# The end of an mLSTM layer: norm sums on another engine, gating before the norm, and two tiles projected one after the other

**Trace summary.** One profiled execution on the slowest core, in us unless ns is written; L12 is line 12 of the kernel. 1 busy time (PEld: TensorE's weight loads), 2 busy tenths in 40 slices (PEclk: granted clock), 3 DMA queues, 4 the chain that ended last, 5 costly groups with the idle time before them and its releaser, 6 DMA issues.

```text
span 1177.9 us, 14048 instructions
## 1 busy us (share of the span) xinstructions
PE 1056.8 (90%) x5369; PEld 548.6 (47%) x5369; DVE 492.6 (42%) x945; ACT 257.6 (22%) x531; POOL 206.9 (18%) x219
## 2 busy tenths in 40 slices
PE   3899989788998999999999598999858889989897
PEld 2346446444454454444454443445633555544442
DVE  2256569564034322222231769433852624322125
ACT  2123123475123000000011433114420211100001
POOL 0201023000110543133111000100001244441000
PEclk9999999999999999999999899899959789999999
DMA  9553239900619599999998952224338689999993
GB/s 342 176 199 142 71 134 326 379 20 8 278 46 384 182 380 420 417 419 416 368 424 309 344 177 71 72 72 150 137 151 324 278 323 417 409 415 418 426 416 122
DMA packets 72639, 311.00 MB, mean 264 GB/s; under 512 B 9772, under 2 KB 12008, under 8 KB 55147
## 3 DMA queue, kind: packets, MB, share of 16 engines
q1 hardware_dynamic: 61915, 291.07, 62.9%
q0 software_dynamic: 9776, 15.59, 3.9%
q10 hardware_dynamic: 864, 3.15, 0.7%
HBM read 306.83 MB, written 16.65 MB: 275 GB/s over the span
## 4 chain that ended last, share of the span: by engine, by line
PE 73%; DVE 11%; DMA 8%; ACT 4%; issue 2%; SPq 0%; POOL 0%; DVEq 0%; ACTq 0%
PE psum L2265 11%; PE psum L2268 9%; PE psum L1341 7%; DMA ring<-in_moe_w 7%; PE psum L700 6%; PE psum L2304 6%; PE psum L2299 5%; PE psum L1463 5%; PE psum L423 4%; PE psum L1476 2%; PE psum L631 2%; PE psum L1983 1%; PE psum L1010 1%; PE psum L692 1%; DMA ring<-in_w_mod 1%
## 5 line engine op out<-in xcount | busy, mean ns | idle before, releaser
L2426 POOL DMA_INDIRECT arena<-hdram,idxl x116 | 116.7, 1006 | 246.2 <-DVE arena L2367 154.0
L2380 DVE TENSOR_TENSOR arena<-arena,psum 128x512 f32<-128x512 f32 x32 | 22.0, 688 | 263.2 <-PE psum L2265 135.5
L1463 PE MATMUL psum<-arena,ring 128*128 128x512 f32 (+1 forms) x256 | 100.6, 550 | 1.3 <-ACT arena L555 1.3
L1341 PE MATMUL psum<-ring,arena 128*128 128x512 f32 x192 | 85.0, 603 | 1.5 <-ACT arena L1322 1.5
L2340 ACT ACTIVATE arena<-psum 128x512 f32<-128x512 f32 x32 | 19.1, 597 | 288.4 <-PE psum L2299 172.0
L2265 PE MATMUL psum<-arena 128*64 128x256 f32 x672 | 78.4, 391 | 2.3 <-issue 2.3
L1463 PEld LDWEIGHTS psum<-arena,ring 128*128 128x128 f32 x256 | 48.8, 194 | 47.2 <-issue 44.0
L2265 PE MATMUL psum<-ring,arena 128*64 128x256 f32 x608 | 68.6, 380 | 2.3 <-DMA ring<-in_moe_w 1.6
L2268 PE MATMUL psum<-arena 128*128 128x512 f32 x160 | 69.8, 593 | 0.8 <-DMA arena<-in_moe_w 0.8
L700 PE MATMUL psum<-ring,arena 128*128 128x512 f32 (+1 forms) x192 | 69.0, 522 | 0.0
L1375 POOL TENSOR_TENSOR wide<-wide,arena 128x512 f32<-128x512 f32 x12 | 15.2, 1265 | 305.6 <-DVE arena L1355 305.6
(11 more groups left out here) (427 smaller groups left out, 1487.5 us busy)
## 6 DMA issues: line engine op xcount, KB each, us to landing
ring<-in_moe_w SPq DMA_DIRECT2D x46, 2048.0 KB, 17.3
arena<-in_moe_w SPq DMA_DIRECT2D x45, 2048.0 KB, 17.2
ring<-in_w_mod SPq DMA_DIRECT2D x24, 2048.0 KB, 8.8
ring<-in_od_w_in SPq DMA_DIRECT2D x6, 2048.0 KB, 11.4
wide<-in_moe_w SPq DMA_DIRECT2D x5, 2048.0 KB, 28.7
ring<-in_ev_w_in SPq DMA_DIRECT2D x3, 2048.0 KB, 16.7
arena<-ydram SPq DMA_DIRECT2D x6, 1024.0 KB, 7.2
ring<-in_ev_w_out SPq DMA_DIRECT2D x2, 2048.0 KB, 9.4
```

The lines of the kernel that those rows point to most:

```text
L1341: mm = pe.matmul(bank(out_bank(n)), catT[:, k, P * t:P * t + P], w[:, k, :], start=k == 0, stop=k == KD - 1)
L1463: mm = pe.matmul(bank(bk, tok.stop - tok.start), w[:, k, P * (b % 4):P * (b % 4) + P], hT[:, k, tok], start=k == 0, stop=k == KD - 1)
L2426: pool.indirect_dma_start(xq[e % NX][:, 256 * g:256 * g + 256], None, xrows(l), bass.IndirectOffsetOnAxis(ap=idxl[:, g, e:e + 1], axis=0), ...
```

**Timings so far.**

- time, median of 3: 1181.76 us (1177.32 to 1182.02)
- profiled execution, time / span: 1179.53 us / 1177.9 us
- busy, TensorE (PE): 1056.8 us, 90%
- busy, VectorE (DVE): 492.6 us, 42%
- busy, ScalarE (ACT): 257.6 us, 22%
- HBM traffic over the span: 275 GB/s
- chain that ended last: PE, DVE, DMA, ACT: 73%, 11%, 8%, 4%

**Reference program.**

```python
def odd_mixer(...):
    ...
    h_l = 0.0
    for d in range(2):                       # forward and backward scan
        ...
        yl, _ = mlstm_scan(f(ql), f(kl), f(vl), ..., sc)
        h_l = h_l + f(yl)
    def out(hh, o):
        hh = rmsnorm(hh, head_norm.reshape(ML_HEADS, ML_V_DIM)).reshape(...)   # per head of 128
        return (hh * jax.nn.sigmoid(o)) @ w_out                                # 1024 x 1024

def reference(...):
    ...
    x_lat = x_lat + g_m * m_lat              # g_m: the gate row of the modulation
    h_lat = rmsnorm(x_lat, norm_ffn[l]) * (1.0 + sc_f) + sh_f
    x_lat = x_lat + g_f * moe(h_lat, router_w, router_b, moe_w1[l], moe_w3[l], moe_w2[l])
```

**Modification.**

- The per-head sums of squares of the finished tiles are made by ScalarE (Square with an accumulated output, a head at a time), into a buffer of their own.
- The product with the output gate is taken of the unnormed tile, and written to a new buffer `gcat`; the scale of the norm is applied to that, in two halves that are signalled one by one. The factor 0.5 moves into the variance.
- Tile 3 is normed, turned and projected ahead of tile 2's turning, which comes behind the second unit of the projection. The units go in the order tile 3, tile 2, and so do the norms behind them.
- The gate row is spread behind the last scan step into other PSUM banks, ahead of the turning of tile 3.
- The early expert loads wait for `cat_full` (the second tile turned) in place of `cat_ready` (the second tile gated).
- Smaller parts: the states start as copies of the first products and not from zeros, one instruction less in each result, one group of scaled keys and the fetch of the Exp table come earlier.

The diff, cut to its core:

```diff
     def dve_rstd(n, width, a=0):
 
+        dve_var(n, 1.0 / width, EPS, a)
+        dve_rstd_end(n, a)
+
+    def dve_var(n, scale, eps, a):
+        dve.tensor_scalar(stat2[:, 0, a:a + n], stat[:, a:a + n], scale, eps, ALU.mult, ALU.add).then_inc(S("var_ready"), 1)
+
+    def dve_rstd_end(n, a):
         v, y, t = (stat2[:, j, a:a + n] for j in range(3))
...
+            if l == 1 and n in (0, 2):
+                pe.wait_ge(S("num_done"), (9, 11)[n // 2])
+                pe.wait_ge(*pe_more("cat_act", 2))
             for k in range(KD):
                 mm = pe.matmul(bank(out_bank(n)), catT[:, k, P * t:P * t + P], w[:, k, :], start=k == 0, stop=k == KD - 1)
             mm.then_inc(S("out_full"), 1)
+            if l == 1 and n == 1:
+                pe_grown()
+                pe_ml_out(1)
...
+    LAST_TILES = [([2], [3]), ([3], [2])]
...
                 act_keys(2)
+                act_keys(1)
+        act_fetch(ACT.Exp)
...
     def dve_ml_prepare():
-        for d in range(2):
-            dve_step(dve.memset(state[d], 0.0))
...
+        pe.wait_ge(S("exp_ready"), 16 + 8)
+        pe_grow(1, 0, (0,), 4)
...
-            x, y = (den[:, q, 4 * part:4 * part + 4].rearrange("p (o j) -> p o j", o=2) for q in range(2))
+            y = den[:, 0, 4 * part:4 * part + 4].rearrange("p (o j) -> p o j", o=2)
             c = DIR1 * d + 4 * part
-            dve_step(dve.tensor_copy(x, v[:, :, :, DV]))
-            dve_step(dve.scalar_tensor_tensor(y, x, -1.0, x, ALU.mult, ALU.max))
-            dve_step(dve.tensor_tensor(y, y, coq[:, t, 2, c:c + 4].rearrange("p (j o) -> p o j", j=2), ALU.max))
+            dve_step(dve.tensor_tensor(y, v[:, :, :, DV], coq[:, t, 2, c:c + 4].rearrange("p (j o) -> p o j", j=2), ALU.max))
+            dve_step(dve.scalar_tensor_tensor(y, v[:, :, :, DV], -1.0, y, ALU.mult, ALU.max))
             dve_step(dve.reciprocal(y, y))
...
+            if st == 0:
+                v = state[d][:, 0:3, :].rearrange("p b n -> p (b n)")
+                dve_step(dve.tensor_copy(v, bank(7, 3 * VA)))
+                dve.tensor_copy(state[d][:, 3, :], sprod(i, 3)).then_inc(S("sstate_done"), 1)
+            for b in range(4) if st else ():
...
         for n in range(4):
             if n in (1, 2):
                 weights(n + 1)
-            if n == 3:
-                dve_ml_out(OUT_ORDER[0])
             results(n, 0)
             if n < 3:
                 decayed(n + 1)
+            if n >= 2:
+                dve_mod((NORM_MOD1, LIST_MOD1)[n - 2])
+            if n == 3:
+                dve_ml_end(0)
             results(n, 1)
             if n < 2:
                 new_state(4 + n)
             else:
-                dve_mod((NORM_MOD1, LIST_MOD1)[n - 2])
+                dve_ml_gate(n - 2)
...
-        act_keys(1)
...
+        act_fetch(ACT.Sqrt)
+        act_ml_sums(0, 0)
+        act_ml_sums(0, 1)
+        act_rstd(H, 16)
         act_mod(LIST_MOD1)
 
+        act.wait_ge(S("wts_ready"), 16 + 8)
+        act_grow((0,), grow_out[1:], 4)
+        act_ml_sums(1, 0)
+        act_ml_out(0)
+        act_ml_sums(1, 1)
+        act_rstd(H, 24)
+        act_ml_out(1)
...
-    def dve_ml_out(t):
-
-        dve_step(dve.tensor_tensor(num, hacc[:, t, :], hacc[:, t, :], ALU.mult))
-        dve_step(dve.tensor_reduce(stat[:, 0:H], num.rearrange("p (h n) -> p h n", h=H), AX.X, ALU.add))
-        dve_rstd(H, DV)
-        rstd = stat2[:, 1, 0:H]
-        dve_step(dve.tensor_scalar(rstd, rstd, 0.5, None, ALU.mult))
-        v = hacc[:, t, :]
-        dve_step(dve.tensor_tensor(heads(v), heads(v), rstd.unsqueeze(2).broadcast_to([P, H, DV]), ALU.mult))
-        dve.tensor_tensor(v, v, og[:, t, :], ALU.mult).then_inc(S("cat_ready"), 1)
-
-    def pe_ml_out():
-        pe.wait_ge(S("num_done"), 8)
-        for i, t in enumerate(OUT_ORDER):
+    def act_ml_sums(i, part):
+
+        act.wait_ge(S("num_done"), summed(2 + i, part))
+        for j in range(4):
+            h = 4 * part + j
+            last = act.activation(wto[0][part][:, j, :], hacc[:, OUT_ORDER[i], P * h:P * h + P], ACT.Square,
+                                  accum_out=stat[:, 16 + 8 * i + h:17 + 8 * i + h])
+        last.then_inc(S("sum_ready"), 1)
+
+    def dve_ml_gate(i):
+
+        t = OUT_ORDER[i]
+        dve.wait_ge(S("num_done"), summed(2 + i, 1))
+        dve_step(dve.tensor_tensor(gcat[i], hacc[:, t, :], og[:, t, :], ALU.mult))
+        dve.wait_ge(*dve_more("sum_ready", 2))
+        dve_var(H, 4.0 / DV, 4.0 * EPS, 16 + 8 * i)
+
+    def dve_ml_end(i):
+
+        dve_rstd_end(H, 16 + 8 * i)
+        for half in range(2):
+            v = gcat[i][:, 512 * half:512 * half + 512].rearrange("p (h n) -> p h n", h=4)
+            a = 16 + 8 * i + 4 * half
+            dve.tensor_tensor(v, v, stat2[:, 1, a:a + 4].unsqueeze(2).broadcast_to([P, 4, DV]), ALU.mult
+                              ).then_inc(S("cat_ready"), 1)
+
+    def cat_bank(i, half):
+        return (6, 4)[i] + half
+
+    def pe_ml_out(i):
+        for half in range(2):
+            if i == 0 and half == 1:
+                pe.wait_ge(S("mcol_done"), LIST_MOD1 + 1)
             pe.wait_ge(*pe_more("cat_ready"))
-            for half in range(2):
-                for b in range(4):
-                    mm = pe.transpose(psum[:, 2 * t + half, P * b:P * b + P], hacc[:, t, 512 * half + P * b:512 * half + P * b + P], ident)
-                mm.then_inc(S("cat_full"), 1)
-        pe.wait_ge(*pe_more("cat_act", 4))
-
-    def act_ml_out():
-        for i, t in enumerate(OUT_ORDER):
-            act_rstd(H)
-            for half in range(2):
-                act.wait_ge(*act_more("cat_full"))
-                act.activation(catT[:, 4 * half:4 * half + 4, P * (t + 2):P * (t + 3)], bank(2 * t + half).rearrange("p (b n) -> p b n", b=4),
-                               ACT.Copy).then_inc(S("cat_act"), 1)
...
+    def act_ml_out(i):
+        t = OUT_ORDER[i]
+        for half in range(2):
+            act.wait_ge(*act_more("cat_full"))
+            act.activation(catT[:, 4 * half:4 * half + 4, P * (t + 2):P * (t + 3)],
+                           bank(cat_bank(i, half)).rearrange("p (b n) -> p b n", b=4), ACT.Copy).then_inc(S("cat_act"), 1)
...
-        return (S("o_done"), 1) if l == 0 else (S("cat_ready"), NT + 2)
+        return (S("o_done"), 1) if l == 0 else (S("cat_full"), NT + 4)
...
-            act_ml_out()
-            act.wait_ge(S("comb_done"), NT)
-            act_grow((0,), grow_out)
...
-            dve_ml_out(OUT_ORDER[1])
+            dve_ml_end(1)
...
             pe_ml()
-            pe_ml_out()
-            pe_grow(1, 0, (0,))
+            pe_ml_out(0)
             pe_out(1, OD0 + 9)
-            pe_norm_part(1, 1, LAT[:1])
-            pe_norm_part(1, 1, LAT[1:])
+            pe_norm_part(1, 1, [3], last=False)
+            pe_norm_part(1, 1, [2], last=True)
```

More of the change, by code:

```diff
@@ L485, in dve_rstd @@
     def dve_rstd(n, width, a=0):
+        dve_var(n, 1.0 / width, EPS, a)
[3 more added lines that the diff above has]
+    def dve_rstd_end(n, a):
         v, y, t = (stat2[:, j, a:a + n] for j in range(3))
-        dve.tensor_scalar(v, stat[:, a:a + n], 1.0 / width, EPS, ALU.mult, ALU.add).then_inc(S("var_ready"), 1)
         dve.wait_ge(*dve_more("rstd_guess"))
@@ L599, in pe_norm_block, with pe_norm_part @@
         mm.then_inc(S("ht_full"), 1)
-    def pe_norm_part(l, which, part):
+    def pe_norm_part(l, which, part, last=None):
         pe.wait_ge(*pe_more("xn_ready", len(part)))
@@ L607, in pe_norm_part @@
                                   turned_rows(l, which, t)[:, P * k:P * k + P], ident)
-            if t % 2:
+            if t % 2 if last is None else last:
                 mm.then_inc(S("ht_full"), 1)
@@ L1299, in act_att, with pe_grow @@
                 act.activation(rspread, bank(7), ACT.Copy).then_inc(S("r_copied"), 1)
-    def pe_grow(l, which, streams):
+    def pe_grow(l, which, streams, base=6):
         blk = 16 + 24 * which
@@ L1311, in pe_grow, with pe_grown, act_grow @@
                 for k in range(4):
-                    mm = pe.matmul(psum[:, 6 + half, P * k:P * k + P],
+                    mm = pe.matmul(psum[:, base + half, P * k:P * k + P],
                                    mcol[:, l, blk + 4 * half + k, s:s + 1].broadcast_to([P, P]), ident, start=True, stop=True)
                 mm.then_inc(S("grow_full"), 1)
+        if (l, which) != (1, 0):
+            pe_grown()
+    def pe_grown():
         for _ in range(2):
             pe.wait_ge(*pe_more("grow_done"))
-    def act_grow(streams, rows):
+    def act_grow(streams, rows, base=6):
         for s in streams:
@@ L1321, in act_grow @@
                 act.wait_ge(*act_more("grow_full"))
-                act.activation(rows[s][:, 512 * half:512 * half + 512], bank(6 + half), ACT.Copy).then_inc(S("grow_done"), 1)
+                act.activation(rows[s][:, 512 * half:512 * half + 512], bank(base + half), ACT.Copy).then_inc(S("grow_done"), 1)
     def otmp(i):
         return view(8192 + 512 * (i % 2), [512])
```

(73 more changed lines are left out.)

**Estimate beforehand.** It took VectorE and TensorE in turn to bound the changed stage, and the experts' weight stream from about 950 us. 15 - 3 + 2 gave about 14 us, less 2 for the stream: 12 us, so 1170 us, range 1163 to 1178.

**Outcome.** The edit saved 1.6% of the run time.

The changed kernel takes 1161.32 us (median, 1156.49 to 1162.8), the kernel before 1181.89 us (1177.32 to 1182.07). The ratio is 0.9837, with a 95% interval of 0.9816 to 0.9858: about 20 us less. The profiled execution has a span of 1159.3 us, where before it had 1177.9.

What follows compares the result with a forecast made beforehand.

Steps and rivals of the forecast that it cites:

- the path: End of the mixer: VectorE and TensorE run one after the other; tile 2's norm, turning and gate row leave the way.
- The start of the projection: End of the mixer: tile 3's projection starts near 863 us instead of 878.64, some 15 us sooner.
- small cuts: Upstream of the projection: these and the Exp table's 1.28 us give 1 to 3 us, entered in the sum as 2.
- the second tile's turning: Inside the projection, behind two units: turning tile 2 and its copy come back on the path, about 3 us.
- the load stream: Behind the mixer: early expert loads issued 8 or 9 us later, near 880 us; 2 us taken off for the squeeze.
- the table's 1.28 us: Upstream of the projection: the Exp table's 1.28 us, counted with the small cuts as 1 to 3 us.
- The way to the other side: Behind the mixer: the stream decides everything, later issue moves it 8.5 us, 1190 us; slower by over 0.5% given 0.04.

**Why the prediction was partly right and its number wrong.**

The forecast was 1170 us, between 1163 and 1178; the kernel took 1161.3. The direction and the path held, the size did not: about 12 us were forecast and 20.6 measured. Three terms of the sum were wrong. The start of the projection was to come 17 us sooner, 15 by the order and 2 by small cuts, and came 21.1 sooner; the second tile's turning was to cost 3 us of that, and cost 0.1; and 2 us were taken off for the load stream, of which the stage behind the projection shows nothing.

**The main cause.** The end of the output projection comes 21.0 us sooner (99.26 to 78.30 us, counted from the last group of matmuls ahead of the change), and the whole of it reaches the end: from there to the last instruction it is 269.74 us before and 269.58 after. That these two agree to 0.2 us is in part luck; over six kernels the stage took 267.7 to 270.8 us. Two things bring the projection forward. With the old order put back alone (both tiles turned, then the gate row, then the projection) its end falls back by 9.0 us, and the kernel takes 1169.8 us. With the old arithmetic put back alone (squares, sums, scale and gate on VectorE, and the small cuts undone) it falls back by 8.1 us, and the kernel takes 1166.8 us. By the times the two weigh 8.5 and 5.5 us. In both a part is TensorE's clock: with the old order the gate row takes 3.77 us in place of 1.95, with the old arithmetic the first two units of the projection take 16.93 in place of 13.97. Another 2.1 us come from a reordering that both kernels keep, and 1.7 show only when order and arithmetic are old together.

**Right: the path.** The prediction read that TensorE stood behind VectorE, and that the second tile's norm and the gate row would leave the path. The norm did: tile 2 is ready at 864.35 us, while tile 3's projection runs from 860.08 to 874.05. The gate row left the place between the second turning and the projection, but not the path: it now runs ahead of tile 3's turning, from 855.38 us for 1.80 us, and the chain still goes through it and its copy.

**Too small: the start of the projection.** The forecast gave 15 us for the order and the norm and 1 to 3 for the cuts upstream. The first measured 17.0 and the second 4.1. Measured from the start of the last modulation row (L423, a group of matmuls that TensorE runs ahead of the last scan results) to the start of the projection, the stage shrank from 26.32 us (852.32 to 878.64) to 9.37 (850.71 to 860.08), so by 17.0. Ahead of that row 4.1 us went: 2.05 by the arithmetic and the earlier table and keys, 2.1 because a small reduction that the row waits for no longer stands behind the second half of a tile's results. The prediction named the table's 1.28 us, but not that wait. What makes up the other 2 us, 17.0 in place of 15, no run takes apart.

**Wrong: the turning of tile 2 costs 3 us.** The prediction put the turning and its copy back on the path, at the length that the turning had in the trace of before. It costs a gap of 1.70 us, but the four units around it take 27.96 us and not 29.54, so the projection with the turning in it lasts 29.64 us, as long as it did without. What this step left out is the clock, 1.6 of its 2.9 us; the other 1.3 are the gap, 1.70 in place of 3. The trace of before had the granted clock at 0.50 from 860 to 880 us, over both turnings, the gate row and the start of the projection, and the prediction took all of their durations as given. Filler matmuls put into those waits of the kernel before, nothing else, bring the projection's end 4.3 us forward and the time to 1176.4 us. In the changed kernel TensorE's waits ahead of the projection are 0.36, 0.50 and 1.08 us, and the clock stays at 1.00.

**Not seen: 2 us off for the load stream.** The prediction expected the first expert loads 8 or 9 us later and took 2 us off for that. They came 3.5 us later, and only 1.0 counted from the last group of matmuls ahead of the change, mostly because the projection before them began sooner. The stage behind the projection lost nothing (269.74, 269.58). The stream had idle time, a share of 0.36 in the ten us from 930, and used all of it: its share is 0.99 or more in every ten us from 880 to 1120 us. That also leaves it no more room. With tile 2 turned one unit earlier, and so the loads started 6.9 us sooner, the stage behind the projection took 267.73 us, 1.9 less, but the kernel took 1160.7 us, no difference that can be told. So whether the later issue costs the changed kernel some 2 us, against itself with earlier loads, stays open. The way to the other side that the prediction named, a stream whose idle time can't be used because slots come free too late, did not come about: the slots that the next loads need came 19.2 us sooner (951.49 to 932.27), with TensorE.

Corrected, the sum is 17.0 and 4.1 for the start, less 0.1 for the turning in the projection, and nothing for the stream: 21 us.

**What to carry to other kernels.**

When an engine waits in several places of one stage, look at the granted clock there before taking the durations of that stage as fixed: work in place of the waits can also shorten what comes behind them (4.3 us in the kernel before, by filler alone), and waits that come back can cost twice, as with the old arithmetic: 5.2 us of delay and 3.0 of slower matmuls. Split a last step by tiles so that the first tile's long work covers the second tile's chain, and then look for small waits that a plain reordering removes. A load that starts later costs little as long as the stream behind it has idle time that waits for slots; read that from its share in the stages that follow. Once the share is full from the first load to the last, as in the changed kernel (0.99 or more from 880 to 1120 us), that room is used up, and the start of the loads is the next thing to look at.

**What was not expected of the hardware.**

Eighty-eight transposes of a constant, 11.6 us of TensorE work that nothing reads, made the kernel before 5 us faster (1176.4 against 1181.4 us, 3 to 7 us by the interval): with them the granted clock from 870 to 880 us was 1.00 in place of 0.50. With the old arithmetic put back into the changed order, TensorE waited 1.69 and 2.77 us just ahead of the projection; the granted clock of the stage from 860 to 870 us was then 0.66, and the first two units took 16.93 us. In the changed kernel, where the waits there are 0.36, 0.50 and 1.08 us, the clock was 1.00 and they took 13.97.
